# A hybrid decoder block: order of work inside a span of the mixer, and the first expert pass's transfers placed in the routing

### Which function is being tuned?

```python
proj = rmsnorm(h, norm_mix) @ w_in
hq, hf, hi, hg, mm, mo, mif, gates = split(proj)
q_h = silu(hq); f = lb + (1 - lb) * sigmoid(hf)          # branch A, HGRN2, by chunks
y_hg = head_rmsnorm(hgrn2_chunkwise(q_h, 1 - f, hi, log f)) * silu(hg)
c = silu(causal_depthwise_conv(mm))                      # branch B, mLSTM, by chunks
q_m = c @ wq; k_m = c @ wk; v_m = mm @ wv
y_ml = (head_rmsnorm(mlstm_chunkwise(q_m, k_m, v_m, ...)) + skip * c) * sigmoid(mo)
g = sigmoid(gates)
h = h + (g[0] * (y_hg @ w_branch_hg) + g[1] * (y_ml @ w_branch_ml)) @ w_out

xt = rmsnorm(h)                                          # 1024 tokens
top_v, top_e = top_k(xt @ router_w + router_b, 4)        # of 32 experts
w = softmax(top_v)
for each expert e:                                       # its tokens, in blocks
    a = clamped_swiglu(x[tokens of e] @ w_gu[e] + b_gu[e])
    out[tokens of e] += w * (a @ w_dn[e] + b_dn[e])
return rmsnorm(h + out)
```

### What does the change do?

In a span:
- the products of the output gate (hg), with the small products "cols" and "wp" before them, move ahead of the query-key products (qkm, kt, vm) in all lists;
- gates and branches run in the order of OUTPUT_ORDER;
- VectorE takes the scores out and makes the weights before it makes the decayed keys of the next chunk;
- the high and low parts of three weight chunks are made one or two key decays earlier.

In the routing:
- the destinations are handed over for each k, and the rank products are two instead of sixteen;
- the raw weight buffers, the ids and the gathered rows are allocated for both stages, and the first expert's five weight transfers, its ids and its gather are issued in the routing; in the loop, the gather is issued at the end of a pass instead of at the start of the next one.

```diff
+OUTPUT_ORDER = [("gates", 0), ("gates", 1), ("branches", 0), ("gates", 2), ("branches", 1), ("gates", 3),
+                ("branches", 2), ("branches", 3)]
...
@@ span_jobs
     for j in range(H):
         b.add(("hq", j), "D")
+    b.add("cols", "D")
+    b.add("wp", "D")
+    for j in range(H):
+        b.add(("hg", j), "D")
     for j in range(H):
         b.add(("qkm", j), "A")
     for i in range(NCH):
         b.add(("kt", i), "A")
         b.add(("vm", i), "D")
-    b.add("cols", "D")
-    b.add("wp", "D")
-    for j in range(H):
-        b.add(("hg", j), "D")
...
@@ mixer, gpsimd
                     key_decay(0, i)
-                    if i in (2, 4, 6):
-                        lo(at["hi", 1] + i // 2)
+                    if i in (1, 3, 5):
+                        lo(at["hi", 1] + (i + 1) // 2)
...
+                for n in range(at["g0", 2], at["g0", 6] + 4):
+                    lo(n)
+                    if n in (at["g1", 5], at["g1", 7]):
+                        merge(0 if n == at["g1", 5] else 2)
+                        merge(1 if n == at["g1", 5] else 3)
+                for n in range(at["b0", 2], at["b1", 3] + 1):
+                    lo(n)
+                for m in range(4, 8):
+                    merge(m)
...
@@ mixer, vector
                     if c:
                         norms_out(c - 1)
-                    if c + 1 < NCH:
-                        decayed_keys(c + 1)
                     ready(("sc", c))
                     link(v.copy_predicated(sct[:], ...
...
                     freed(("qk", c))
+                    if c + 1 < NCH:
+                        decayed_keys(c + 1)
                     if c:
                         branches_out(c - 1)
...
@@ mixer, scalar
-                key_exps(0, 0, 4)
+                key_exps(0, 0, 3)
                 hi(at["hi", 3])
-                key_exps(0, 4, 7)
+                key_exps(0, 3, 6)
                 hi(at["hq", 0])
-                key_exps(0, 7, 8)
+                key_exps(0, 6, 8)
...
@@ mixer, tensor
+                pe.wait_ge(ev("row_exps"), 1)
+                begin("cols")
...
+                begin("wp")
+                pe.wait_ge(ev("dwp"), 1)
...
+                for u in range(4):
+                    project_split("hg", u, ("hg", u))
                 pe.wait_ge(ev("conv_ready"), H)
                 for h in range(H):
                     begin(("qkm", h))
...
+                for u in range(4):
+                    project_split("mo", u, ("mo", u))
...
+                for kind, m in OUTPUT_ORDER:
+                    if kind == "gates":
+                        for g in ("g0", "g1"):
+                            for j in range(2):
+                                project_split(g, 2 * m + j, (g, m, j))
+                        if m == 0:
+                            turn_outputs(NCH - 1)
+                    else:
+                        branch("b0", m, yh_hi, yh_lo)
+                        branch("b1", m, ym_hi, ym_lo)
...
@@ routing, sync
+            sp.wait_ge(ev("plan_made"), 1)
+            expert = first_pass.expert_of(sp, 0)
+            for n in range(AHEAD):
+                first_pass.load_weights(sp, expert, n)
             for i in range(NT):
                 sp.wait_ge(ev("hb_made"), 2 * (i + 1))
...
@@ routing, gpsimd
             for k in range(TOPK):
+                pool.wait_ge(ev("dest"), k + 1)
                 for i in range(NT):
...
+            pool.wait_ge(ev("plan_made"), 1)
+            row0 = first_pass.first_row(pool, 0)
             pool.wait_ge(ev("table"), 16 * TOPK * NT)
+            first_pass.fetch_ids(row0)
+            pool.wait_ge(ev("ids"), 32)
+            first_pass.gather()
...
@@ routing, vector
-            link(v.tensor_copy(dest[:], destf[:]))
-            dve.sem_inc(ev("dest"), 1)
+                v.tensor_copy(dest[:, k], destf[:, k]).then_inc(ev("dest"), 1)
...
@@ routing, tensor
-            for i in range(NT):
-                o = ps[:, 0, i * E:(i + 1) * E]
-                t.matmul(o, tri[:], chosen[:, i], start=True, stop=False)
-                t.matmul(o, ones[:], before[:, i], start=False, stop=True)
+            o = ps[:, 0, 0:NT * E]
+            t.matmul(o, tri[:], chosen[:].rearrange("p t e -> p (t e)"), start=True, stop=False)
+            t.matmul(o, ones[:], before[:, 0:NT].rearrange("p t e -> p (t e)"), start=False, stop=True)
```

More of the change, by code:

```diff
@@ L163, in span_jobs @@
         b.add(("dm", c), "D", 2)
[L164 to L175, removed]
+    for kind, m in OUTPUT_ORDER:
+        if kind == "gates":
+            for g in ("g0", "g1"):
+                for j in range(2):
+                    b.add((g, m, j), "A")
+            if m == 0:
+                b.add(("yh", NCH - 1), "D")
+                b.add(("ym", NCH - 1), "D")
+        else:
+            for w in ("b0", "b1"):
+                for j in range(2):
+                    b.add((w, m, j), "D")
     for u in range(4):
@@ L192, in weight_chunks @@
             out.append((name, u, c0 if name == "hi" else c0 + u * P))
-    for m in range(4):
-        out += [(g, 2 * m + j, c + (2 * m + j) * P) for g, c in (("g0", C_G0), ("g1", C_G1)) for j in range(2)]
-        out += [("b0", m, m * WC), ("b1", m, m * WC)]
+    for kind, m in OUTPUT_ORDER:
+        if kind == "gates":
+            out += [(g, 2 * m + j, c + (2 * m + j) * P) for g, c in (("g0", C_G0), ("g1", C_G1)) for j in range(2)]
+        else:
+            out += [("b0", m, m * WC), ("b1", m, m * WC)]
     for u in range(4):
@@ L446, in _, with merge @@
                         key_decay(c, i)
[L448 to L453, removed]
+                def merge(m):
                     pool.wait_ge(ev("branches"), m + 1)
                     g.tensor_tensor(merged[:, m], merged[:, m], ml_gated(m), ALU.add).then_inc(ev("merged"), 1)
-                    if m % 2 and m < 6:
-                        lo(at["b0", m // 2 + 1])
-                        lo(at["b1", m // 2 + 1])
+                for n in range(at["g0", 2], at["g0", 6] + 4):
[7 more added lines that the diff above has]
+                    merge(m)
                 span_end(pool, s)
@@ L602, in _ @@
                 link(v.tensor_tensor(qin[:], qin[:], sgh[:], ALU.mult), "qin")
[L603 to L606, removed]
                 ready("cols")
@@ L613, in _ @@
                 for j in range(H):
-                    link(v.tensor_scalar(conv[:, j], conv[:, j], skp[:, j:j + 1], None, ALU.mult))
-                for j in range(H):
                     dve.wait_ge(ev("hg_sig"), j + 1)
@@ L618, in _ @@
                     freed(("hg", j))
+                for i in range(NCH):
+                    ready(("vm", i))
+                    link(v.tensor_copy(va[:, i, :, 0:P], bank(("vm", i)).rearrange("p (h v) -> p h v", h=H)), "vm")
+                    freed(("vm", i))
+                for j in range(H):
+                    link(v.tensor_scalar(conv[:, j], conv[:, j], skp[:, j:j + 1], None, ALU.mult))
                 def norms_out(c):
@@ L865, in _ @@
                     link(a.activation(qin[:, j], bank(("hq", j), P, SPAN), ACT.Sigmoid), "hq_sig")
+                hi(at["hg", 3])
+                act.wait_ge(ev("qin"), 1)
+                for j in range(H):
+                    hi(at["mo", j])
+                    ready(("hg", j))
+                    link(a.activation(sgh[:, j], bank(("hg", j), P, SPAN), ACT.Sigmoid), "hg_sig")
                 for j in range(H):
@@ L870, in _ @@
                     freed(("qkm", j))
-                hi(at["hg", 3])
                 for i in range(NCH):
@@ L875, in _ @@
                     freed(("kt", i))
[L876 to L880, removed]
                 act.wait_ge(ev("conv_ready"), H)
@@ L936, in _ @@
                 functions(nc, SIGMOID)
[L937 to L947, removed]
+                for n in range(at["g0", 0], at["b1", 3] + 1):
+                    w, m = L[n][0:2]
+                    if w in ("g0", "g1"):
+                        if m >= 4:
+                            act.wait_ge(ev("branches"), 2 * (m // 2 - 1))
+                        ready((w, m // 2, m % 2))
+                        link(a.activation((gate0 if w == "g0" else gate1)[:, m % 4], bank((w, m // 2, m % 2), P, SPAN),
+                                          ACT.Sigmoid), "gates")
+                        freed((w, m // 2, m % 2))
+                    if n + NRING <= at["b1", 3]:
+                        hi(n + NRING)
+                    if n == at["g1", 1]:
                         outputs_hi(slice((NCH - 1) * CH, SPAN), NCH)
-                    if m < 3:
-                        for n in range(at["g0", 2 * m + 2], at["g0", 2 * m + 2] + 4):
-                            hi(n)
                 for u in range(4):
@@ L1071, in _ @@
                             project_split(name, u, (name, u))
+                pe.wait_ge(ev("row_exps"), 1)
+                begin("cols")
+                for c in range(NCH):
+                    for n, r in enumerate((rc, ra, rb, rd)):
```

(105 more changed lines are left out.)

32 lines of the change are left out of this document (9 added, 23 removed).

### What does the profiler show before the change?

How to read it: one execution, slowest core, us unless ns; L and a number is a source line. 1 busy time by engine, 2 the same in 40 slices (tenths; PEclk the granted TensorE clock), 3 DMA queues, 4 the chain that set the end, 5 groups by cost and what they waited for, 6 DMA issues and landing times. The chain is left out here.

```text
span 2999.6 us, 47141 instructions
## 1 busy us (share of the span) xinstructions
PE 2701.6 (90%) x16268; PEld 2402.5 (80%) x16269; DVE 1799.3 (60%) x2202; ACT 1461.3 (49%) x1722; POOL 900.6 (30%) x757
## 2 busy tenths in 40 slices
PE   5889978989788898559999999999999999999994
PEld 5689967889687897248988888898888889888883
DVE  3743028340274602666777777687777768777776
ACT  4443135432353422054565566556556655655665
POOL 4443315425054150422222131222213122221312
PEclk9979979889898799579999999999999999999997
DMA  4212433215232043386886887788778768867877
GB/s 108 77 50 78 141 106 99 57 50 169 92 92 77 29 118 135 113 323 230 288 290 232 275 296 254 241 289 290 233 273 290 260 231 297 292 231 270 292 268 258
DMA packets 387716, 584.63 MB, mean 195 GB/s; under 512 B 28640, under 2 KB 164320, under 8 KB 387552
## 3 DMA queue, kind: packets, MB, share of 16 engines
q1 hardware_dynamic: 367584, 536.07, 52.9%
q0 software_dynamic: 20032, 47.25, 6.2%
HBM read 548.19 MB, written 48.55 MB: 199 GB/s over the span
## 5 line engine op out<-in xcount | busy, mean ns | idle before, releaser
L1914 DVE TENSOR_TENSOR wlo<-raw,whi 128x2048 fp32r<-128x2048 f32 x389 | 882.8, 2287 | 309.8 <-ACT whi L1849 309.8
L1849 ACT CAST whi<-raw 128x2048 fp32r<-128x2048 f32 x389 | 779.8, 2024 | 112.1 <-PE eps L1761 46.5
L418 POOL TENSOR_TENSOR ring_parts<-ring,ring_parts 128x1024 fp32r<-128x1024 f32 x144 | 354.6, 2471 | 632.7 <-ACTq L767 632.4
L1669 POOL DMA_INDIRECT sum_rows<-yA,toA x33 | 63.8, 1934 | 1023.0 <-ACT yB L1895 697.6
L1002 PE MATMUL ps<-xrow_parts,ring_parts 128*128 128x384 f32 x1728 | 323.4, 340 | 16.1 <-POOL ring_parts L418 16.1
L1002 PEld LDWEIGHTS ps<-xrow_parts,ring_parts 128*128 128x128 f32 x1728 | 304.8, 191 | 19.6 <-POOL ring_parts L418 18.9
L794 ACT CAST ring_parts<-ring 128x1024 fp32r<-128x1024 f32 x144 | 151.2, 1050 | 228.0 <-DMA ring<-w_in 193.3
L1786 PE MATMUL eps<-xhi,whi 128*128 128x224 f32 x1920 | 234.9, 275 | 4.7 <-issue 4.7
L1786 PE MATMUL eps<-xhi,wlo 128*128 128x224 f32 x1920 | 233.9, 274 | 0.0
L1786 PE MATMUL eps<-xlo,whi 128*128 128x224 f32 x1920 | 233.9, 274 | 0.0
L1786 PEld LDWEIGHTS eps<-xhi,whi 128*128 128x128 f32 x1920 | 224.0, 192 | 10.7 <-issue 10.7
(11 more groups left out here) (382 smaller groups left out, 4224.4 us busy)
## 6 DMA issues: line engine op xcount, KB each, us to landing
raw<-exp_w_gu SPq DMA_DIRECT2D x261, 1024.0 KB, 7.5
raw<-exp_w_down SPq DMA_DIRECT2D x128, 1024.0 KB, 7.9
ring<-w_in SPq DMA_DIRECT2D x120, 512.0 KB, 3.9
ring<-w_out SPq DMA_DIRECT2D x12, 1024.0 KB, 7.7
xrow<-rows SPq DMA_DIRECT2D x7, 1536.0 KB, 6.8
ring<-w_branch_hg SPq DMA_DIRECT2D x12, 512.0 KB, 3.4
ring<-w_branch_ml SPq DMA_DIRECT2D x12, 512.0 KB, 3.4
h_rows<-region SPq DMA_DIRECT2D x3, 1536.0 KB, 10.9
```

What stands on the lines that cost most here:

```text
L418: g.tensor_tensor(lo_part(n), raw_part(n), hi_part(n).bitcast(F32), ALU.subtract)\
L1669: g.indirect_dma_start(out=d["sum"], out_offset=bass.IndirectOffsetOnAxis(ap=to[b][0:NB[b]], axis=0), in_=y_[b][0:NB[b]], in_offset=None, ...
L1849: a.copy(placed(whi, n), taken(n)).then_inc(ev("hi_made"), 1)
L1914: v.tensor_tensor(placed(wlo, n), taken(n), placed(whi, n).bitcast(F32), ALU.subtract) .then_inc(ev("lo_made"), 1)
```

### How fast was the old version?

| | before |
|---|---|
| time, median of 3 | 3002.73 us (3001.91 to 3003.49) |
| profiled execution: time | 3001.48 us |
| its span | 2999.6 us |
| mean granted TensorE clock | 0.931 |
| TensorE busy (matmul) | 2701.6 us, 90% |
| VectorE busy | 1799.3 us, 60% |
| ScalarE busy | 1461.3 us, 49% |
| GpSimd busy | 900.6 us, 30% |

### What did the forecast say?

TensorE was taken to set the pace in the mixer's spans. Savings of 17 us a span (51 us in three) and 17 us in routing summed to 68 us, 2935 us; returning waits made it 2941 us, range 2918 to 2970.

### Faster or slower?

The edit saved 2.4% of the run time.

The changed kernel takes 2930.45 us (median of 4, 2928.77 to 2931.84) against 3002.93 us for the kernel before in the same comparison: a ratio of 0.9759 (95% interval 0.9742 to 0.9776), 72 us less. The profiled execution took 2930.63 us, with a span of 2929.0 us, so 70.6 us less span than before.

A forecast was written before the change was run, and what follows sets the result against it.

The forecast's parts named there:

- its last step: Whole kernel: a little taken off the 68 us sum for waits coming back elsewhere in a span, from 2935 to 2941 us.
- Gates of two quarters first: Mixer span, before branch products: four gate products fill the 5.4 us wait, half clock costs another 2.5 us; 8 us.
- Scores taken out ahead of the next keys: Mixer chunks: decayed keys moved behind the scores let TensorE run on; 5 of 7.9 us of waits counted per span.
- the 7.9 us of waits: Mixer chunks: TensorE waits of 5.8 and 2.1 us behind DVE's next decayed keys; 5 us counted as saved.
- Output-gate products ahead of the query-key products: Mixer span, before key products: TensorE's 7.1 us wait for DVE shrinks to about 4.2 us; 2.9 us saved.
- a wait of 4.2 us for the decay differences: Mixer span: wait left because a transpose and a product need dwp, which DVE finishes at 518.3 us.
- High and low parts one decay sooner: Mixer span: earlier high parts of a weight may give 1 us.
- First expert pass begun in the routing: Routing to experts: first tokens there at about 1283 instead of 1302.6 us, weights loaded already; 17 us counted.
- some 4 us: Routing: scatters start this much sooner by a destination vector for each k and fewer rank matmuls.
- chain of 18 us for ids and gather: Routing to experts: ids and gather follow the scatters at once, taking 18 us as before (1284.6 to 1302.6).
- a passing sentence: Routing to experts: the prediction said only that weights are loaded already, with no size of their own.
- The way to the slow side: Mixer pace goes to weight ring or DVE, spans lose 8 us, loads delay routing's stores; about 3012 us; slower 0.03.

### Why was the prediction right?

The prediction was 2941 us, between 2918 and 2970 us; measured were 2930.45 us. It is right in direction and range, and in the waits that it named. But one term of its sum can't be found in the runs, two were too small, one matched partly by luck, and its last step, taking 6 us off the sum of 68 us for waits that come back elsewhere in a span, was wrong: such waits did come back (2.13 us in the second chunk, 1.1 us ahead of a value product), but the shorter sections measured below contain them already.

The main cause of the 72 us: in each of the mixer's three spans TensorE, which sets the pace there, stands waiting less for results of ScalarE and VectorE. Other products now stand in front of two of the waits, and for the third VectorE gives out the scores before it does its other work. That is 55.0 us of the profiled span's 70.6 us; another 17.3 us come from the routing's first VectorE instruction to the first expert product, 15.6 of them from beginning the first expert pass's transfers in the routing and 1.7 from a shorter routing; the experts behind are 1.7 us longer. Put back one by one, the gate order alone costs 30.5 us (2960.96 us), the keys ahead of the scores 26.7 us (2957.12 us), the order of the query-key products 8.0 us (2938.45 us), the tokens' fetch 10.4 us (2940.87 us), the weights' 7.6 us (2938.04 us). In the profiled executions the mixer is 25.5, 25.1 and 5.1 us longer with each of the three orders put back (it ends at 1173.94, 1173.57 and 1153.54 instead of 1148.45 us); their sum is 55.7 us beside the 55.0 us saved, so they hardly overlap. That the two agree so closely is partly chance, as the chunk sections were 5.8 and 3.4 us shorter with the gates and with the query-key products put back; the sections concerned alone give 28.5, 22.2 and 8.6 us. The two transfers do overlap: 10.6 and 7.9 us of the way from the experts' table load to the first product, 15.6 us with both.

- **Gates of two quarters first, forecast 8 us a span.** Measured 9.6 to 9.9 us, by comparing the section from the first gate product to the output projection (112.4 us before, 102.8 us after, second span). Its parts in the second span of before: the wait of 5.44 us ahead of the first branch product; 2.7 us for running the first quarter's branch products partly at half clock (666.33 less 655.34 is 10.99 us, against 8.32 us for the same products after); and 1.4 us that the forecast did not have, 0.47 us in each later quarter (25.43 us before, 24.96 us after), where the first branch product waited 0.18 us for its low part and its group ran longer. TensorE's granted clock shows the half-clock share; the profile's table by stretches gives, for the second span of before from 649.0 to 666.3 us (columns: stretch, its us, then the busy us of TensorE's products, its weight loads, VectorE, ScalarE and GpSimd, the granted clock, DMA share, GB/s):

```profile
649.00:655.30 6.30, 0.90 (x9) 0.66 (x7) 3.86 (x10) 2.80 (x5) 2.50 (x2) 0.91 0.33 83
655.30:666.30 11.00, 10.96 (x48) 10.99 (x49) 2.99 (x5) 2.13 (x3) 4.78 (x2) 0.74 0.19 49
```

  After, the second quarter's gates and the same branch products run at 1.00:

```profile
621.30:638.80 17.50, 17.50 (x106) 17.47 (x105) 5.81 (x11) 7.50 (x11) 9.62 (x4) 1.00 0.43 121
638.80:647.20 8.40, 8.40 (x51) 8.40 (x50) 1.67 (x3) 2.48 (x3) 4.81 (x2) 1.00 0.50 127
```

  So the clock fell from 2.4 to 1.2 GHz during the wait of 5.44 us, and it rose again during the branch products. The Trainium skill, "TensorE: Matmul & The Clock Gate", section "What's actually happening", says that throttled is the array's default state and that activity releases it; by that rule a wait costs more than its own length, and this trace agrees: 8.1 us for a wait of 5.44 us.

- **Scores taken out ahead of the next keys, forecast 5 us a span.** Measured 6.7 us in the second and third span and 4.5 us in the first. The step was mis-sized: it counted only idle time. In the second span TensorE's idle time in the chunks fell by 5.0 us, from 7.8 us (67.00 less 59.18) to 2.8 us (60.00 less 57.18), the forecast's 5 us, since VectorE's own work gives back part of the 7.9 us of waits (one of 2.13 us is new). But the products themselves also took 2.0 us less, at a granted clock of 0.72 instead of 0.67. How much of these 2.0 us belongs to the change is open: kernels with the same instructions in this section took 57.8 to 60.3 us for it. With the old order alone put back the three chunk sections were 22.2 us longer. The two stretches of the profile's table, before and after:

```profile
565.00:632.00 67.00, 59.18 (x416) 55.39 (x414) 42.07 (x91) 29.64 (x97) 16.20 (x18) 0.67 0.03 9
```

```profile
544.60:604.60 60.00, 57.18 (x415) 52.89 (x412) 39.86 (x92) 29.67 (x97) 15.47 (x18) 0.72 0.04 10
```

- **Output-gate products ahead of the query-key products, forecast 2.9 us a span.** This held in size. TensorE waited 7.1 us before. The forecast left a wait of 4.2 us for the decay differences; it was 2.8 to 3.6 us, but a new one of 1.1 us for VectorE stands ahead of a value product, which the forecast did not have. In all three spans the part up to the first chunk is 7.5 us shorter than before, and with the old order alone put back it is 8.6 us longer again; the forecast had 8.7 us.

- **High and low parts one decay sooner, forecast 1 us a span.** This term can't be found in the runs. With these parts put back, the kernel took 2932.64 us, which can't be told from 2930.45 us, and its mixer was 1.6 us shorter. The forecast gave no row for it. Each part is made one decay sooner. The wait ahead of the first query product fell from 1.8 to 1.3 us and that product begins 1.5 to 2.2 us sooner, but the next product's low part comes only 0.3 to 1.0 us sooner, so TensorE waits 4.80 instead of 3.59 us there, and the third product begins within 0.4 us of where it did.

- **First expert pass begun in the routing, forecast 17 us.** Measured 17.3 us, but that the sum matches is partly luck. The scatters start 4.9 us sooner after the routing's start (18.1 instead of 23.1 us; forecast "some 4 us"), and ids and gather follow at once. But it is no longer the gather that releases the transposes: it is the end of the routing, at 75.5 us after its start where it was 77.2 us (the forecast had left it in its place); the last row store is issued 2.1 us sooner. Counted from the routing's start, the transposes begin 23.1 us sooner, and 5.9 us of this is given back behind them: ScalarE and VectorE now make the parts of two weights while the tokens stand ready, work that fell into the wait for the tokens before, and the first product comes 15.1 instead of 9.2 us after the first transposes. The forecast's chain of 18 us for ids and gather was too long (13.0 us from the ids' fetch to the transposes with the tokens alone put back). And it gave the weights only a passing sentence: with them alone back in the experts stage ScalarE waited 4.74 and 1.31 us for them and 7.6 us were lost. The Trainium skill, "DMA: Bandwidth & Descriptors", section "Rules for kernel authors", advises to issue a transfer early and to wait for it late, so that its fixed cost overlaps with work. The trace agrees: from the stage's table load to the first expert product it is 15.5 us with both transfers early, 23.4 us with the weights late, 26.1 us with the tokens late, and 31.1 us before. Handing over the destinations sooner and making the ranks in fewer products were not put back by themselves. In the changed kernel the gather lands 72.3 us after the routing's start, 3.2 us ahead of the routing's end, so it had that much to spare; what these two changes are worth alone is not shown. Neither is the gather at the end of a pass in the loop: from the first expert product on, all seven kernels that have it took 0.9 to 2.5 us longer than the kernel before.

- **The way to the slow side, with the weight ring as the new limit (3012 us),** did not come. The last row store of the routing landed 74.7 us after its start, 2.0 us sooner than before, with the weights' transfers ahead of it. After the change the gates and branches run from 604.6 to 705.6 us without a wait of TensorE that the profile shows.

### What carries over to other kernels?

Where one engine sets the pace and its list of work is fixed, look at each of its waits for a neighbour's result, and put work that is already possible in front of it; price such a wait by its length plus what the products behind it lose at half clock, here 5.4 and 2.7 us. An engine with time to spare should give out what the leading engine waits for first and do its preparatory work for the next step behind it, even if the sum of its work stays the same. A step that is only brought forward ahead of a chain whose next link is unchanged may give nothing: read the wait of the product after it as well. Where a transfer is begun sooner, look at what else the first product needs: here the wait for the tokens had also hidden 5.9 us of work on the weights.

### What did the runs show of the hardware that was not expected?

The chunk section keeps much of its half clock though TensorE hardly stands still in it: with the change it is busy for 57.18 of 60.00 us at a granted clock of 0.72, and its longest wait is 2.13 us, while the gate products behind it run at 1.00 (16.70 of 16.70 us busy). Within the section the clock changes in the middle of a stretch of equal products; from TensorE's timeline of after:

```profile
574.95 0.64 PE L1162 MATMUL ps<-sh,qin 128*128 128x128 f32 x2
575.37 0.47 PE L1163 MATMUL ps<-vh,sct 128*128 128x128 f32 x2
575.68 0.39 PE L1162 MATMUL ps<-sh,qin 128*128 128x128 f32 x2
```

The section took 60.0, 57.8 (with the old gate order, first span) or 57.9 us (with the old key products, second and third span) with the same instructions in it: where the clock changes differs from kernel to kernel. Effects of 2 us a span can't be read from one such section.

The routing from its first VectorE instruction to the first tokens' transposes took 75.9 us in the changed kernel, but 79.9 us with the keys ahead of the scores and 80.1 us with the later parts, though nothing in the routing differs between them. The traces place it: in all three the last row store is issued 72.4 us after the routing's start, and the routing ends 0.9 us after it lands, which is at 74.7 us in the changed kernel and at 78.5 and 78.7 us in the other two. In these, the last scatter landed at 64.3 and 64.5 instead of 61.3 us, though it was issued at the same 58.6 us, and the gather behind it landed at 77.3 and 77.4 instead of 72.3 us, so that gather and last store were under way together. With the tokens put back behind the routing, the last scatter was late too (63.5 us), but no gather ran, and the store landed at 74.7 us. Why the scatters landed late stays open.
